# POOL instead of ScalarE rounds the weight panels that are woven with the prompt's attention

### What is the reference?

```python
h = rms_norm(x) @ w_in                      # q, k, v, indexer, GLA inputs and two gates
attn_o = dsa_attention(q, qi, wi, ...)      # each query keeps the top 128 keys of the indexer's score
gla_o  = gla_recurrence(gq, gk, gv, log_a)
g_out  = rms_norm(gla_o) * silu(gr)
merged = sigmoid(gate_a) * (attn_o @ w_oa) + sigmoid(gate_b) * (g_out @ w_ob)
x = x + merged @ w_o
x = x + (silu(rms_norm(x) @ w_gate) * (rms_norm(x) @ w_up)) @ w_down
```

### What does the change do?

The planner marks every panel whose weights are prepared after the step `heads` (the first logits) and before the woven stretch is over. These are 6 panels in each layer, 12 of 160: the last of them is the second panel of the merge (`oab`). For a marked panel ScalarE does nothing, and POOL waits for the raw panel and for the free slot, copies `w_raw` to `w_hi` itself, waits for that copy, and subtracts as before. The counts that the other panels wait for skip the marked ones.

```diff
@@ -306,6 +306,8 @@
         if p < N_PANELS and p not in self.split_panels:
             self.split_panels.add(p)
+            if self.attending:
+                self.on_pool.add(p)
             self.add("weights", p)
@@ -359,6 +361,7 @@
             if n < len(items):
                 for step in items[n]:
+                    self.attending = self.attending or step[0] == "heads"
                     self.extra_step(step)
@@ -471,6 +474,8 @@
         self.split_panels = set()
+        self.on_pool = set()
+        self.attending = False
@@ -1917,7 +1924,13 @@
                     n = panel_cols(p)
-                    e.wait_ge(w_hi_done, p + 1)
+                    if p in plan.on_pool:
+                        e.wait_ge(raw_ready[p % RAW_RING], 16 * RAW_READY[p])
+                        e.wait_ge(*panel_done(p - 2))
+                        e.tensor_copy(w_hi[:, p % 2, 0:n], w_raw[:, p % RAW_RING, 0:n]).then_inc(pool_hi_done, 1)
+                        e.wait_ge(pool_hi_done, sum(q <= p for q in plan.on_pool))
+                    else:
+                        e.wait_ge(w_hi_done, sum(q not in plan.on_pool for q in range(p + 1)))
                     if p >= 2:
                         e.wait_ge(*panel_done(p - 2))
                     e.tensor_tensor(w_lo[:, p % 2, 0:n], w_raw[:, p % RAW_RING, 0:n],
@@ -2029,7 +2042,7 @@
                 def copy_w(p):
 
-                    if p == 0:
+                    if p == 0 or p in plan.on_pool:
                         return
```

More of the change, by code:

```diff
@@ L901, in build @@
         w_lo_done = semaphore("w_lo_done")
+        pool_hi_done = semaphore("pool_hi_done")
         staged = semaphore("staged")
```

### What does the profiler show before the change?

The page is one execution under the profiler, slowest core; times in us unless marked ns, Lnnn a source line. Parts: engine busy times, 40 slices in busy tenths (PEclk is TensorE's granted clock), DMA queues, the critical chain, the costliest instruction groups (busy, mean ns, idle before and its releaser), DMA issues.

```text
span 1787.5 us, 33218 instructions
## 1 busy us (share of the span) xinstructions
PE 1731.1 (97%) x12738; PEld 1627.0 (91%) x12738; DVE 1085.6 (61%) x2089; ACT 798.4 (45%) x1544; POOL 783.9 (44%) x510
## 2 busy tenths in 40 slices
PE   8998999999999999999999989999999999999998
PEld 6885998889999999999988869978899999999998
DVE  2758675464688438528537677835647872583472
ACT  5443224564466336426434422336645652463352
POOL 2324351523446446446333324525234563564452
PEclk9999999999999999999999999999999999999999
DMA  4222234214323323413122223341323233234122
GB/s 160 77 78 72 69 82 127 69 37 131 95 67 95 112 60 95 121 39 89 56 80 77 64 73 81 84 136 48 93 85 95 72 95 107 60 95 116 51 57 80
DMA packets 263302, 151.05 MB, mean 85 GB/s; under 512 B 15910, under 2 KB 255594, under 8 KB 263146
## 3 DMA queue, kind: packets, MB, share of 16 engines
q1 hardware_dynamic: 262968, 148.86, 30.0%
q10 hardware_dynamic: 178, 0.07, 0.0%
HBM read 141.53 MB, written 7.37 MB: 83 GB/s over the span
## 4 chain that ended last, share of the span: by engine, by line
PE 81%; DVE 13%; ACT 3%; issue 2%; DMA 0%; POOL 0%; ACTq 0%; DVEq 0%
PE prod L1484 39%; PE prod L1540 8%; PE prod L1541 8%; PE prod L1542 8%; PE prod L1428 2%; PE prod L1429 2%; PE prod L1430 2%; PE aux L1899 1%; DVE scores L2843 1%; PE aux L1887 1%; DVE top L2841 1%; DVE scores L2826 1%; PE aux L1862 1%; DVE aux L2658 1%; ACT w_hi L2038 1%
## 5 line engine op out<-in xcount | busy, mean ns | idle before, releaser
L1923 POOL TENSOR_TENSOR w_lo<-w_raw,w_hi 128x1024 fp32r<-128x1024 f32 (+2 forms) x160 | 369.0, 2306 | 718.7 <-ACT w_hi L2038 706.1
L2038 ACT ACTIVATE w_hi<-w_raw 128x1024 fp32r<-128x1024 f32 (+2 forms) x159 | 162.2, 1020 | 278.9 <-PE prod L1484 247.7
L1484 PE MATMUL prod<-in_hi,w_hi 128*128 128x288 f32 x1024 | 235.6, 312 | 18.9 <-DVE gv_rows L2481 11.3
L1484 PE MATMUL prod<-in_hi,w_lo 128*128 128x288 f32 x1024 | 221.3, 298 | 0.0
L1484 PE MATMUL prod<-in_lo,w_hi 128*128 128x288 f32 x1024 | 220.7, 297 | 0.0
L1540 PE MATMUL prod<-t_hi,ff_hi 128*128 128x288 f32 x704 | 208.6, 296 | 1.1 <-ACT in_sum L2092 0.6
L1484 PE MATMUL prod<-mid_hi,w_hi 128*128 128x288 f32 x960 | 207.7, 298 | 2.0 <-DVE mid_lo L2417 2.0
L1541 PE MATMUL prod<-t_lo,ff_hi 128*128 128x288 f32 x704 | 207.9, 295 | 0.0
L1542 PE MATMUL prod<-t_hi,ff_lo 128*128 128x288 f32 x704 | 207.1, 294 | 0.0
L1484 PE MATMUL prod<-mid_lo,w_hi 128*128 128x288 f32 x960 | 206.3, 296 | 0.0
L1484 PE MATMUL prod<-mid_hi,w_lo 128*128 128x288 f32 x960 | 206.3, 296 | 0.0
(11 more groups left out here) (333 smaller groups left out, 3760.8 us busy)
## 6 DMA issues: line engine op xcount, KB each, us to landing
w_raw<-in_w_in SPq DMA_DIRECT2D x72, 512.0 KB, 4.0
ff_gate<-in_w_ffn_gu SPq DMA_DIRECT2D x44, 512.0 KB, 5.1
ff_up<-in_w_ffn_gu SPq DMA_DIRECT2D x44, 512.0 KB, 3.9
w_raw<-in_w_ffn_down SPq DMA_DIRECT2D x32, 512.0 KB, 3.8
w_raw<-in_w_o SPq DMA_DIRECT2D x16, 512.0 KB, 3.8
w_raw<-in_w_ffn_down SPq DMA_DIRECT2D x16, 384.0 KB, 3.3
k_pages<-in_cache_k SPq DMA_DIRECT2D x32, 128.0 KB, 2.1
v_pages<-in_cache_v SPq DMA_DIRECT2D x32, 128.0 KB, 2.1
```

The costliest lines, as they stand in the source:

```text
L1484: ins = e.matmul(slot(g)[:, h, :], w[:, slot_w, i * P:(i + 1) * P], a[:, i, h * HALF:(h + 1) * HALF], start=first, stop=last)
L1923: e.tensor_tensor(w_lo[:, p % 2, 0:n], w_raw[:, p % RAW_RING, 0:n], w_hi[:, p % 2, 0:n].bitcast(F32), ALU.subtract).then_inc(w_lo_done, 1)
L2038: e.activation(w_hi[:, p % 2, 0:n], w_raw[:, p % RAW_RING, 0:n], ACT.Copy).then_inc(w_hi_done, 1)
```

### How fast was the old version?

| what | value |
|---|---|
| median of 3 runs | 1788.8 us (1788.6 to 1789.45) |
| profiled execution, its own time | 1789.28 us |
| its span in the trace | 1787.5 us |
| granted TensorE clock, mean | 0.99 |
| busy, whole span: PE, DVE, ACT, POOL | 97%, 61%, 45%, 44% |
| 326 to 402 us (76 us): PE, DVE, ACT, POOL busy | 70.50, 46.02, 49.73, 30.74 us |
| 1206 to 1282 us (76 us): PE, DVE, ACT, POOL busy | 70.50, 45.75, 49.71, 31.22 us |
| rounding on ScalarE (line 2038), 159 panels | 1020 ns each |
| subtraction on POOL (line 1923), 160 panels | 2306 ns each |
| ScalarE's rounding on the chain that ended last, layer 0 | at 347.55, 359.75, 374.90, 401.42 us |
| the same, layer 1 | at 1228.04, 1240.23, 1255.39, 1281.88 us |

### Did it help?

About level: a run takes 0.16% more time than it did.

The kernel after the change takes 1791.58 us, the median of 16 runs (1788.57 to 1794.57), against 1788.7 us for the kernel before (16 runs, 1786.16 to 1790.05). The ratio is 1.0016, with a 95% interval of 1.0008 to 1.0023: about 2.9 us slower. The forecast was 1784.4 us, 4.4 us faster, with a range up to 1789.0 us.

The account below looks back on a forecast made before the run. It took TensorE as bound by its own work, broken by short softmax waits. Per layer 3.6 us gained minus 1.4 us lost, over two layers 4.4 us less: 1784.4 us, range 1780.5 to 1789.0 us.

Parts of the forecast that it names:

- The wait of 1.63 us: TensorE's idle time in layer 0 until ScalarE copies the transposed probabilities; removing the rounding ahead was to give 0.95 us.
- The wait behind that last rounding: TensorE's wait after the last marked panel's rounding, ahead of the gates' table load; called its longest, removal worth 1.06 us.
- Its estimate of 1.2 us for the copy: POOL's added copy of a panel, reading one operand where the 2.36 us subtraction reads two: about 1.2 us, bound 2.4 us.
- the price of holding VectorE off and of late low halves: POOL's six copies per layer delay VectorE's scaling of the probabilities and the next keys' low halves: 1.4 us per layer lost.
- the 3.6 us per layer: Gain from taking four roundings on the chain off ScalarE in each layer: about 0.95 + 0.56 + 1.06 + 1.06 us.
- The rounding of 0.95 us at 359.75 us: Second of four ScalarE roundings on layer 0's chain; removal worth at most the 0.56 us TensorE idle it ends.
- the low half of the keys: POOL's result for the next keys, pushed back by the copies; said to have about 1 us to spare.
- The rounding of 1.06 us at 374.90 us: Third of four ScalarE roundings on layer 0's chain; its removal was counted as a gain of 1.06 us.
- The strongest way to a slower kernel: Copy takes 2.4 us, keys' low halves late twice per layer, scaling behind every copy: 5 us against 3.6, about 1791.6 us.

### Why was the prediction wrong?

**What it had right.** It said that TensorE is bound by its own work while the attention is woven in and broken by short waits, and that ScalarE's rounding stands on the path ahead of the copy of the transposed probabilities and of the gates' table load. The wait of 1.63 us fell to 0.71 us (0.95 us forecast, 0.92 us measured), and with the last panel's copy alone on POOL the stretch around the woven attention (320.17 to 407.27 us in layer 0 before) is 1.34 and 1.29 us shorter in the two layers and the kernel takes 1785.34 us, against 1788.82 us before (1.06 us per layer forecast). The wait behind that last rounding is not TensorE's longest there, as it said, but the second longest: 1.54 us against 1.63 us. Its estimate of 1.2 us for the copy was near: the copy took 1.04 us, and the subtraction with two inputs 2.34 us. The Trainium skill, GPSIMD Engine Reference, section 3.1, puts a body of few operations at 1.03 cycles per element and `tensor_tensor` at about 2.6, the floor for two inputs. If the copy counts as such a body, that is a ratio of about 2.5, an estimate from that page; the traces show 1.04 us against 2.34 us, a ratio of 2.25.

**The step that failed** is the price of holding VectorE off and of late low halves, which the sum put at 1.4 us per layer for all six copies ("I take 1.4 us per layer for that."). The copy of the first marked panel alone, with the other five roundings on ScalarE, made the stretch around the woven attention 2.41 us longer in layer 0 and 3.94 us in layer 1. The price had no row behind it and took each copy as one more short hold-off. But a copy moves the subtraction behind it, and what counts is what stands at the new place. Before, the subtraction of the first marked panel began at 335.38 us, and a scaling that began at 336.45 us waited for the rest of it, 1.39 us. With the copy ahead of it, the subtraction began at 336.09 us, just as the scaling did (336.05 us), and the scaling took 2.46 us. VectorE's scaling is what TensorE waits for there, so TensorE's wait rose from 0.89 to 2.17 us.

**The main cause of the outcome is that first copy of each layer.** With it alone on POOL, the kernel took 1794.27 us, 5.45 us more than before (ratio 1.0030). With it alone put back on ScalarE and the other five kept on POOL, the kernel took 1785.98 us (ratio 0.9986), where all six took 1791.58 us (1.0016). One copy of 1.04 us per layer moves the time by about 5.4 us in either direction.

**Part of its cost the sum did not have at all: TensorE's clock.** Of the 2.4 us that the first copy costs in layer 0, about 1.1 us is the longer hold-off and about 1.3 us is work at half clock: TensorE starts again 1.09 us later than in the kernel before, counted from the start of that stretch, and with that copy alone on POOL the product with the values 12 us further on (351.33 us) is 2.42 us late, while the granted clock was 0.50 from 340 to 342 us. The fall is not sure to come. In three profiled kernels with that copy, six waits of 2.17 to 2.18 us, the clock fell after five. With another VectorE instruction for the scaling and all six copies on POOL, the stretch without a fall was 0.03 us longer than in the kernel with that instruction and no copies, and the stretch with a fall 2.90 us longer.

**Where the rest of the gain went.** Of the 3.6 us per layer that it forecast as gain, the last panel's 1.3 us and the 0.92 us arrive. The rounding of 0.95 us at 359.75 us, counted at 0.56 us, does not: its wait is gone, but TensorE waits 0.19 us for the low half of the keys, which the forecast gave 1 us to spare, a scaling takes 1.49 us (1.41 us before), and waits of 0.20 and 0.62 us for ScalarE follow, the second of which was 0.43 us before. The rounding of 1.06 us at 374.90 us is more than lost in layer 0, where a scaling that began 0.03 us ahead of the subtraction in the record took 2.63 us; in layer 1 the scaling began 0.23 us ahead and took 0.42 us. With the first copy back on ScalarE, and so without a fall of the clock in either stretch, layer 0 is 1.34 us longer than layer 1. The fifth copy makes a scaling of 512 columns take 2.32 us instead of 0.49 us, about 0.85 us per layer in the end.

**The strongest way to a slower kernel** was put at 1791.6 us, which is the measured time, but by a copy of 2.4 us, low halves of the keys late twice per layer and a scaling held behind every copy. The copy takes 1.04 us, the keys' low halves make TensorE wait 0.19 us, and in layer 1 the scaling beside the fourth copy took 0.42 us. That the time agrees is chance.

What stays open: the 16 times of the kernel after lie in three groups, about 1788.6 to 1789.4, 1791.1 to 1791.7 and 1793.1 to 1794.6 us, with mean clocks of mostly 0.991 to 0.992, 0.990 and 0.989. This fits different numbers of falls of the clock, but only an execution of the shortest group has a trace, and in it the clock fell in both layers; what the longer groups add is not shown.

### What carries over to other kernels?

Before an instruction is moved to POOL, lay POOL's new timeline beside VectorE's: here a scaling by tensor_scalar that started during a POOL instruction, or 0.03 to 0.04 us ahead of one, waited for its end, and what mattered was whether a scaling that TensorE waits for stood at the new place, not how much POOL work was added. Move the panels one by one, since here the last alone gave 3.5 us by the medians (2.6 us in the two stretches), the first alone cost 5.45 us, and the four between showed no gain: with the last five on POOL the kernel was 3.1 us faster than before. A wait on TensorE that grew from 0.9 to 2.2 us cost 2.4 to 3.9 us, of which 1.1 us is the wait; the clock fell after it.

### What did the runs show of the hardware?

- POOL's copy of 128x1024 float32 took 1.04 us, the two-input subtraction of the same size 2.34 to 2.57 us, 2.39 us at the median.
- Two POOL instructions one behind the other left a gap of 0.08 us (336.01 to 336.09 us) that a scaling recorded inside it did not get: recorded 0.03 to 0.04 us ahead of the second POOL instruction the tensor_scalar form took 2.46 to 2.63 us, 0.23 us ahead 0.42 us. The tensor_tensor form, recorded 0.04 us ahead, took 0.56 us, and POOL's subtraction 2.77 us.
- A VectorE product with one input in PSUM kept its 0.76 us beside POOL's work, while both forms of the scaling, with all operands in SBUF, were held off. Not every VectorE instruction on SBUF alone is: the reciprocals of 128x1 took 0.15 to 0.17 us throughout, one of them (361.34 us) inside a subtraction that ran from 360.44 to 362.81 us.
- After a wait of 2.17 to 2.18 us the granted clock was 0.50 in five cases and 1.00 in a sixth, with the same plan of steps before it; near 974 us, behind a wait of 2.25 us, it fell in the five profiled kernels where ScalarE rounds the first marked panel and not in the three where POOL does.
